# The order of the output projection's second token tile in a two-layer hybrid encoder

## The edit

The second tile's two quarters run over their first four chunks ahead of the first half's last four, so that after them the first weight slot is read out. Then come the logits of the first tile, the rest of the first half, all of quarter 2, and quarter 3 as before. The load into the first slot waits for part 2 instead of 3, and VectorE does the routing of the first tile ahead of the addition of the half.

```diff
@@ the wait of the loads into the slots of w_out (SyncE)
-                    wait(sp, "wout_mm", l, (3, 5)[n - W_IN_LOADS - 2])
+                    wait(sp, "wout_mm", l, (2, 5)[n - W_IN_LOADS - 2])
@@ TensorE
                 mix_out(l, 1, (0,), range(4))
                 turn_mixed(l, 0)
                 turn_mixed(l, 1)
+                mix_quarters(l, (2, 3), range(4))
+                logits(l, 0)
                 mix_out(l, 1, (0,), range(4, KC))
-                logits(l, 0)
-                mix_quarters(l, (2, 3), range(4))
+                mix_quarters(l, (2,), range(4, KC))
                 turn_mixed(l, 2)
-                mix_quarters(l, (2,), range(4, 6))
+                mix_quarters(l, (3,), range(4, 6))
                 places(l, 0)
-                mix_quarters(l, (2,), range(6, KC))
-                mix_quarters(l, (3,), range(4, 6))
                 logits(l, 1, range(4))
                 turn_mixed(l, 3)
                 mix_quarters(l, (3,), range(6, KC))
@@ VectorE
                 inverse_root(l, 4, 0, 1, D)
-                wait(dve, "wout_mm", l, 2)
+                route(l, 0)
+                wait(dve, "wout_mm", l, 3)
                 mixed(l, 1, (0,), 2)
-                route(l, 0)
                 turned_mixed(l, 2)
```

## What the kernel has to compute

```python
merged = (jax.nn.sigmoid(ga) * (y_attn @ w_up_attn)
          + jax.nn.sigmoid(gb) * (y_hgrn @ w_up_hgrn))
return merged @ w_out                      # output projection, 1024 x 1024
...
x = x + _mixer(h, ...)
h = _rmsnorm(x, ffn_norm_g[l])
# _hier_moe(h): group logits and expert logits h @ w_router, top group,
# top 2 experts in it, then for each expert
#   (silu(hb @ w_gate[e]) * (hb @ w_up[e])) @ w_down[e]
x = x + y
```

## Where the time went without the edit

| | before |
|---|---|
| time, median of 3 | 1369.3 us |
| profiled execution, its time | 1371.02 us |
| profiled execution, its span | 1369.2 us |
| PE busy | 1176.0 us (86%) |
| PEld busy | 737.4 us (54%) |
| DVE busy | 512.2 us (37%) |
| ACT busy | 350.9 us (26%) |
| chain that ended last | PE 53%, DMA 36%, DVE 6% |
| read from HBM | 466.06 MB, 341 GB/s over the span |

### One profiled run, no edit

One profiled execution on the slowest core, in us unless ns is written; L12 is line 12 of the kernel. 1 busy time (PEld: TensorE's weight loads), 2 busy tenths in 40 slices (PEclk: granted clock), 3 DMA queues, 4 the chain that ended last, 5 costly groups with the idle time before them and its releaser, 6 DMA issues.

```text
span 1369.2 us, 27017 instructions
## 1 busy us (share of the span) xinstructions
PE 1176.0 (86%) x11438; PEld 737.4 (54%) x11438; DVE 512.2 (37%) x1161; ACT 350.9 (26%) x1000; POOL 4.0 (0%) x10
## 2 busy tenths in 40 slices
PE   9999999899967777777899999998998767767785
PEld 8888886544433333333487888864444333333342
DVE  3554442535423322322345534334353322322323
ACT  2437640122211111111124467201121111111112
POOL 0000000000000000000000000000000000000000
PEclk9999999999999989989999999999999998998997
DMA  9923365899999999999994233659999999999995
GB/s 336 329 100 124 123 271 213 324 427 430 429 428 433 427 432 431 427 433 428 411 383 139 93 129 126 282 215 410 428 426 429 432 428 433 429 430 433 428 429 219
DMA packets 63134, 468.23 MB, mean 342 GB/s; under 512 B 14489, under 2 KB 18769, under 8 KB 44882
## 3 DMA queue, kind: packets, MB, share of 16 engines
q1 hardware_dynamic: 62466, 466.06, 82.8%
q10 hardware_dynamic: 592, 1.06, 0.2%
HBM read 466.06 MB, written 1.05 MB: 341 GB/s over the span
## 4 chain that ended last, share of the span: by engine, by line
PE 53%; DMA 36%; DVE 6%; ACT 2%; issue 2%; SPq 0%; ACTq 0%; DVEq 0%
DMA ring<-in_w_expert_pair 20%; DMA late<-in_w_expert_pair 16%; PE score L860 14%; PE unit L644 13%; PE unit L641 7%; PE turn L885 3%; DVE yaT L1897 3%; PE unit L796 2%; PE score L724 1%; PE score L780 1%; PE unit L767 1%; PE turn L767 1%; PE out L780 1%; PE out L796 1%; PE turn L876 1%
## 5 line engine op out<-in xcount | busy, mean ns | idle before, releaser
L644 PE MATMUL unit<-deep,ring 128*128 128x256 f32 x896 | 199.0, 380 | 0.0
L1896 DVE TENSOR_SCALAR yaT<-yaT 64x256 f32<-64x256 f32 x64 | 18.3, 285 | 482.6 <-ACT qT L1365 482.6
L860 PE MATMUL score<-ring,qT 128*32 128x256 f32 x2176 | 148.1, 427 | 48.3 <-DMA ring<-in_w_expert_pair 47.1
L644 PEld LDWEIGHTS unit<-deep,ring 128*128 128x128 f32 x896 | 168.2, 190 | 24.8 <-issue 3.0
L860 PE MATMUL score<-late,qT 128*32 128x256 f32 x1664 | 118.2, 442 | 64.6 <-DMA late<-in_w_expert_pair 63.3
L860 PEld LDWEIGHTS score<-ring,qT 128*32 128x32 f32 x2176 | 75.7, 119 | 117.9 <-DMA ring<-in_w_expert_pair 56.7
L844 PE MATMUL score<-x,ft 128*32 128x256 f32 x1024 | 130.1, 636 | 5.5 <-issue 5.5
L860 PEld LDWEIGHTS score<-late,qT 128*32 128x32 f32 x1664 | 59.1, 122 | 121.9 <-issue 85.3
L1364 ACT ACTIVATE yaT<-score 64x256 f32<-64x256 f32 x64 | 24.1, 377 | 380.3 <-PE score L860 380.3
L1897 DVE RECIPROCAL yaT<-yaT 64x256 f32<-64x256 f32 x64 | 111.7, 1745 | 2.2
L641 PE MATMUL unit<-ring,deep 128*128 128x256 f32 x448 | 98.8, 380 | 0.0
(11 more groups left out here) (279 smaller groups left out, 1324.6 us busy)
## 6 DMA issues: line engine op xcount, KB each, us to landing
ring<-in_w_expert_pair SPq DMA_DIRECT2D x28, 4096.0 KB, 23.7
late<-in_w_expert_pair SPq DMA_DIRECT2D x24, 4096.0 KB, 23.4
ring<-in_w_expert_down SPq DMA_DIRECT2D x34, 2048.0 KB, 20.9
gate<-in_w_expert_down SPq DMA_DIRECT2D x26, 2048.0 KB, 21.8
ring<-in_w_in SPq DMA_DIRECT2D x19, 2048.0 KB, 15.8
ring<-in_w_expert_pair SPq DMA_DIRECT2D x8, 2048.0 KB, 7.3
deep<-in_w_expert_pair SPq DMA_DIRECT2D x4, 2048.0 KB, 15.4
ring<-in_w_out SPq DMA_DIRECT2D x4, 2048.0 KB, 8.3
```

The source lines that it names most:

```text
L644: m = pe.matmul(b[:, 256 * a:256 * a + 256], w[:, c, c0 + P * a:c0 + P * a + P], h[:, c, :], start=(c == 0), stop=(c == KC - 1))
L860: m = pe.matmul(part(HB, b)[32 * q:32 * q + 32, :], hs[:, b, c % 2, c // 2, :], (wg, wu)[q // 2][:, c, :].rearrange("p (m j) -> p m j", j= ...
```

## A guess before measuring

The prediction took the hole-free start of the expert loads to bound each layer. A later last slot shifts it 1.3 to 1.6 us, 2.6 to 3.2 us over two layers, giving 1372.3 us, range 1369.3 to 1375.2.

## On the chip

Run time stayed within half a per cent, up by 0.43%.

| | before | with the change |
|---|---|---|
| time, median | 1369.2 us (16 runs, 1364.21 to 1371.13) | 1373.22 us (16 runs, 1370.85 to 1380.32) |
| ratio to before | | 1.0043, 95% interval 1.0031 to 1.0055 |
| profiled execution, time and span | 1371.02 and 1369.2 us | 1375.12 and 1373.3 us |
| PE, DVE busy | 1176.0, 512.2 us | 1175.4, 512.1 us |

What follows compares the result with a forecast made beforehand.

Steps and rivals of the forecast that it cites:

- Where the wait arises: Ahead of the positions matmul: four more chunk-quarters move it to about 247.3 us; TensorE stalls about 1.6 us at quarter 2.
- The early load: First weight slot: freed about 239.3 us instead of 244.68, which buys nothing unless the next load comes earlier too.
- The opposite case: DMA backlog alone decides, the 5.3 us are kept in full, end near 1364 us; faster by over 0.2% had chance 0.12.
- The price: Router, gather and first expert shift alike; idle DMA engines ramp up anew, costing 1.3 to 1.6 us per layer.
- The sum: Shift of 1.3 to 1.6 us in each of two layers, 2.6 to 3.2 us together.
- a layer's end follows the moment from which the loads run without a hole: Expert loads: from 245 us the DMA engines stay loaded until the layer ends, so that moment sets its end.

## Afterwards

### Why the prediction was right in its number and left out part of the price

**The main cause.** The kernel became slower, 1.0043 (1.0031 to 1.0055), because TensorE stands still for 1.3 us at its turn of quarter 2, which VectorE adds to `x` only after the placing and the weights of the first tile. With three matmuls of 256 columns in that wait, and the turn as late as before, the kernel took 1368.63 us and a ratio of 1.0002 (0.9990 to 1.0014). The same wait put into the old order by delaying VectorE, with the first expert at 260.88 us, gave 1.0046 (1.0028 to 1.0064); four more matmuls in the old order, with the first expert at 260.90 us and no wait, gave 0.9996 (0.9980 to 1.0011), each against runs of the kernel before on its own chip. So the place of the loss is shown. By what path the idle time comes to cost what it does is shown only in part, as said below.

**Where the wait arises: right.** The prediction said that four more chunk-quarters stand ahead of the positions matmul and move it to 247.3 us, that the addition of quarter 2 follows it to 249.7, that TensorE stalls about 1.6 us and that the last slot's load goes out at 251.7. The trace shows 247.32, 249.78, 1.30 and 251.59 us. The stall is shorter than the 1.74 us by which the addition moved for two reasons: the turn, which came 0.31 us after the end of the addition before (248.77 against 248.46), comes 0.06 us after it now (250.26 against 250.20), and TensorE's work ahead of the turn ends at 248.96 us (247.90 + 1.06), 0.19 us after 248.77. These 0.25 and 0.19 us are what 1.30 lacks of 1.74.

**The early load: right.** The change issues the load into the first weight slot 5.20 us earlier (239.48 against 244.68 us). The prediction gave this no worth unless the next load came earlier too. With it put back to its old place the changed kernel took 1373.36 us, ratio 1.0028, and the two intervals overlap. From 248 to 252 us the DMA engines of the changed kernel moved nothing. The opposite case, that it is kept in full and the kernel ends near 1364 us, did not come (that figure counted the 5.3 us once; in two layers they would give about 1359 us); even without the wait (quarter 2 added early) the kernel took 1369.77 us, ratio 1.0008.

**The price: the step that failed.** The sum took the loss as a plain shift, 1.3 to 1.6 us in each of two layers, 2.6 to 3.2 us in all, forecast 1372.3 us, and had no term for TensorE's clock. The first expert did move by 1.50 us, but in the old order with four more matmuls ahead of the turn it starts 1.84 us later (260.90 against 259.06 us) and the ratio is 0.9996 (0.9980 to 1.0011), which excludes a net loss of 3 us (1.0022). So the shift alone, with TensorE busy, does not make the kernel slower, and with the wait the ratio gives 5.9 us (0.0043 x 1369), about twice the sum. That the median of 1373.22 us lies near the forecast is in part luck.

What the sum left out, as far as the runs show, is the clock. The wait of 1.29 us in the second layer of the changed kernel is followed by a granted clock of 0.50, the level of 1.2 GHz, from 933 to 939 us, while it was 1.00 up to the wait. Over all runs the mean granted clock is 0.9580 with the change, 0.9616 before and 0.9642 with the wait filled. By the Trainium skill, page "TensorE: Matmul & The Clock Gate", section "Part 1: The HAM clock gate", "the default state is throttled, and activity releases the throttle"; the trace agrees, with 1.00 behind steady work and 0.50 behind the wait. The same section of the Trainium skill calls the count of slow matmuls at a kernel's start run-variable, by the phase at the start; here the clock fell in the second layer and not in the first, behind waits of the same length, and no run here shows why.

**How much of the loss is followed.** In the profiled second layer of the changed kernel the way from the first slot's load to the first expert took 22.26 us against 21.08 in the first, so the lower clock costs 1.2 us there. That and two shifts of 1.5 us make 4.2 us; the ratio is 5.9 us of 1369. A larger difference shows at the end of the first layer. There, windows (stretch, length, busy time and count of PE, PEld, DVE, ACT and POOL, granted clock, DMA share, GB/s) from the matmuls behind the last long wait for the `late` slots (four experts from the end) to the turning of `x` for the second layer, of before, of the change, of the filled change, and of the old order with four more matmuls:

```profile
627.98:684.14 56.16, 45.83 (x550) 23.48 (x550) 15.82 (x31) 8.35 (x23) 0.00 (x0) 0.91 1.01 418
```

```profile
630.24:688.99 58.75, 46.87 (x550) 24.08 (x551) 15.82 (x31) 8.37 (x23) 0.00 (x0) 0.87 0.99 406
```

```profile
628.14:682.25 54.11, 45.15 (x551) 23.34 (x551) 15.82 (x31) 8.35 (x23) 0.00 (x0) 0.92 1.01 420
```

```profile
628.76:682.52 53.76, 42.37 (x550) 22.24 (x551) 15.82 (x31) 8.35 (x23) 0.00 (x0) 0.97 1.00 419
```

The same 550 or 551 matmuls take 58.75 us at a clock of 0.87 with the change, and 54.11 and 53.76 us at 0.92 and 0.97 in the two kernels that are as late but busy. The other two kernels with the wait took 57.89 us (old order, VectorE delayed) and 57.68 us (change, load late), the third busy one (filled, load late) 54.04. That the wait some 380 us earlier sets this clock is not shown: these are single executions, before took 56.16 us, and the changed kernel with quarter 2 added early, which has no wait, took 58.45 us there. How the wait comes to cost 5.9 us in all thus stays open; what is shown over 6 to 16 runs of each kernel is that the kernel is slower where TensorE stands still, and not where it is busy and as late.

**Where the busy shift went.** The prediction also took it that a layer's end follows the moment from which the loads run without a hole. In the profiled execution of the old order with four more matmuls, the 1.84 us at the first expert are 0.78 us at the start of the window above (628.76 against 627.98), and the window ends 1.62 us earlier than before (682.52 against 684.14), at a clock of 0.97 against 0.91. So in this execution the end did not follow the start of the loads: what came with the higher clock outweighed the shift.

The runs point the same way. The mean granted clock is 0.9642 both in the filled change and in the old order with more matmuls, against 0.9616 and 0.9614 before. Of the 52 runs of before 11 are faster than 1367.4 us, and none of the 36 runs of the three busy and late kernels is. A fit to the 134 runs whose clock is on record, with a level for each kernel on each chip, has the time fall by 0.68 us for each 0.001 of mean granted clock. The estimate from it: at the clock of before, the three busy and late kernels would take 1.0 to 2.0 us more than before, give or take 1.1 us each. The old order with VectorE delayed has a mean time of 1375.20 us against 1368.68; 3.1 of these 6.5 us go with its lower clock (0.0046) and 3.4 are left (give or take 1.4), about the shift of the sum. So the shift may well be paid in all these kernels, with the clock giving it back where TensorE is busy and adding as much again where it stands still. Time and clock were only read together here; no run set the clock by itself.

### What to carry to other kernels

When an instruction order is changed, follow the chain between the engines to the first instruction that has nothing to do meanwhile, and count its idle time at a price of its own: here 1.3 us of idle TensorE in each layer cost 0.43%, and the same lateness with TensorE busy did not raise the time. A part of the work that another engine waits for (the addition of quarter 2) belongs ahead of what nobody waits for yet (with it moved, the change had a ratio of 1.0008); where that can't be had, a few matmuls into a free bank can fill the wait (1.0002 here, with the clock at 1.00 through the stage). And the transfer started 5.20 us early was worth nothing that could be measured, since the next one waits for something that did not move forward.

### What the runs showed that was not expected

- Four further matmuls in the old order, useless work by which the first expert starts 1.84 us later in the first layer, left the time at 0.9996 (0.9980 to 1.0011) of before.
- A wait of 1.29 us was followed by the lower clock for over 6 us in the second layer, and one of 1.30 us at the same place of the first layer was not.
- The kernel before spreads over 1364.19 to 1373.88 us in 29 runs on one chip, more than the whole loss; the time falls with the mean granted clock of the run (correlation -0.70), and no single run of it could have settled a difference of 0.4%.
